# A two-layer hybrid decoder step with its inputs laid out on the host, both layers written out, and 128 plain indexer-page transfers per layer issued by POOL from page ids in registers

## The chip, the cores and the metric

The program runs on one core of a Trainium2 chip. The metric is the device time of one execution in microseconds (us); lower is better. PE is the matrix engine, DVE the vector engine, ACT the scalar engine, POOL the GpSimd engine, SP the engine that issues most transfers.

## What is computed (the reference, cut)

Two layers over 512 prompt tokens and 8 sample tokens (one for each of 8 sequences with 2048 past tokens in 16 pages of 128 tokens each).

```python
h = rms_norm(x, g_pre_mix); q, k, v, qi, ki, wi, xp = project(h, w_in, pos)
# indexer: score every key, keep the best (128 for the prompt, 256 for the samples)
s = einsum('bqhl,bqh->bql', relu(einsum('bqhd,bld->bqhl', qi, ki) * IDX_DIM**-0.5), wi)
# samples: ki is read from cache_idx_k[page_table] (8 x 2048 rows of 64), then the new key
_, sel = top_k(s, topk); a = softmax(q . k[sel]) @ v[sel]
m = pool_mixer(...)            # windowed means of xp, then w_pool
x = x + rms_norm(concat(a, m) @ w_out, g_post_mix)
g = h2 @ w_gate; c = conv_b + sum_j ext[j:j+T] * conv_w[j]      # ext = state_conv ++ g
x = x + rms_norm((gelu(c) * (h2 @ w_val)) @ w_down, g_post_ffn)
```

The kernel also returns the new keys, values, indexer keys and the pooling and convolution states.

## The kernel before

The program is written engine by engine, with semaphores by hand: each engine runs its own list, in order, and waits for counts. The activations stand transposed in on-chip memory: `xT` holds 8 tiles of 128 features x 520 tokens. All engines run `layer(l)` in a hardware loop over the two layers; inside, the gate/value tiles of the feed-forward part are a second hardware loop.

**Start.** SP loads the constants `C`, the page table `PT` and the token rows `x_rows`; PE turns the rows (lines 687 to 694), ACT copies them into `xT`. At the top of each layer SP loads nine small pieces of gains, taps and states (lines 508 to 517), and PE turns them (lines 748 to 754) before ACT can scale the first tile of `hT` (line 1158).

**First stage of a layer.** PE forms keys, values and indexer keys of five token tiles (line 765), while ACT and DVE form the token norms. Then come four indexer query tiles (line 725), 24 indexer products (line 828) laced with the pooling input tiles (line 837). DVE finds the best keys of the prompt in rounds of `MAX8` and `MATCH_REPLACE8` (lines 1529 and 1536); 52 of the steps are done before it turns to the samples (`EARLY_ROUNDS`, line 1581).

**Pages.** At the top of a layer POOL issues 64 indirect transfers (line 626), each of which gathers 128 rows of 512 bytes (two tokens a row) by the indices in `idxI` into `IK`:

```python
for j in range(64):                                                     # line 625
    nc.gpsimd.indirect_dma_start(IK[:, j, :], None, page_pairs,
        bass.IndirectOffsetOnAxis(ap=idxI[:, j // NPP, j % NPP:j % NPP + 1], axis=0)
    ).then_inc(pages_in.sem, 16)
```

PE waits for all of them after the 24 products (line 858: `pe.wait_ge(*pages_in(l, 16 * 64))`), turns them four at a time (line 862), ACT copies each group to `KIS` (line 1250), and PE multiplies it with the sample queries (line 854). Only when the last product is there (`sdot_mm`, line 1586) does DVE weigh the scores (line 1589) and sum them (line 1595). The threshold of the 256 best is then found bit by bit, DVE counting and PE adding (line 884), laced with the attention query tiles (line 725). PE's list is in order, so nothing behind line 858 starts before the last page is there.

**POOL's list in a layer**, in order: the 64 gathers; the pooling inputs times the norm (line 635); after the sample scores the window sums (lines 643 to 652); four cosine products (line 614); the list of chosen rows written out and read back (lines 662, 664); 16 + 16 gathers of keys and values (line 669); 8 residual adds (line 620); at the end of the feed-forward part 8 more. The next layer's gathers wait for the down tiles of this one and stand behind those 8 adds.

**Attention and output.** 32 units (a token tile and a head) go round PE, DVE and ACT (lines 984, 1733, 1275, 993, 1005), then the output projection, the feed-forward tiles in three products each (line 740), and the down projection. After each of the 22 gate tiles PE turns the last ten columns of `G` (line 1081) and ACT copies them for the new convolution state. At the program's end PE turns `xT` back into rows (line 1122), ACT copies them and SP writes them out.

Of the kernel before, what the change touches and what calls it, by code (L numbers as in the profile page):

```python
# [19 lines left out]
I32 = mybir.dt.int32  # L20
ALU = mybir.AluOpType
# [3 lines left out]
P = 128  # L25
# [101 lines left out]
EVACS = EVAC_DN + KD  # L127

# [3 lines left out]
CHUNK_DMAS = {0: 3, 1: 1, 2: 1, 3: 1, 4: 1, 5: 4, 6: 4, 7: 1, 8: 3, 9: 3, 10: 3, 11: 3}  # L132


def dmas_before(c):

    return sum(CHUNK_DMAS.get(i, 1) for i in range(c % 2, c + 1, 2))

# [8 lines left out]
def build(nc, A, O, scratch):  # L147
# [28 lines left out]
    with ctx:  # L176
# [24 lines left out]
        vec_rows = sb("vec_rows", [P, P])  # L201
        V = sb("V", [P, P])
        state_rows = sb("state_rows", [P, 512])
        prevs = sb("prevs", [P, 32])
        conv_T = sb("conv_T", [P, NF, 16])
# [8 lines left out]
        conv_rows = QQ[0:16, 0:D_FF]  # L214
# [14 lines left out]
        gpm = sb("gpm", [P, KD])  # L229
# [10 lines left out]
        CVO = QQ[32:42, 0:D_FF]  # L240
# [26 lines left out]
        POUT, POUT2 = QZ[0:15, 0, 0:512], QZ[0:NB, 1, 0:512]  # L267
# [4 lines left out]
        IK = yR[:, 0:64 * P].rearrange("p (j d) -> p j d", j=64)  # L272
        KG = yR[:, 0:16 * P].rearrange("p (j d) -> p j d", j=16)
        VG = yR[:, 2048:4096].rearrange("p (j d) -> p j d", j=16)
# [8 lines left out]
        KIS = moR[:, 0:1024].rearrange("p (a t) -> p a t", a=2)  # L283
# [7 lines left out]
        idxI = sb("idxI", [P, NB, NPP], I32)  # L291
# [29 lines left out]
        x_in = Signal("x_in", 0)  # L321
        x_turned = Signal("x_turned", 0)
        w_in_slot = [Signal("w_in_slot0", 16 * SLOT_DMAS[0]), Signal("w_in_slot1", 16 * SLOT_DMAS[1])]
        w_val_slot = [Signal(f"w_val_slot{u}", 16 * NF // 2) for u in range(2)]
        vec_in = Signal("vec_in", 16 * 9)
        pages_in = Signal("pages_in", 16 * 64)
        prep_mm = Signal("prep_mm", 1)
        prep_ev = Signal("prep_ev", 4)
        x_ready = Signal("x_ready", 16)
# [39 lines left out]
        pg_mm = Signal("pg_mm", 16)  # L369
        pg_ev = Signal("pg_ev", 16)  # L370
        sdot_mm = Signal("sdot_mm", 17)
# [16 lines left out]
        vg_in = Signal("vg_in", 16 * 16)  # L388
# [3 lines left out]
        pout_mm = Signal("pout_mm", 1)  # L392
        pout_ev = Signal("pout_ev", 1)
# [24 lines left out]
        co_mm = Signal("co_mm", NF)  # L418
        co_ev = Signal("co_ev", NF, 1)
        out_conv = Signal("out_conv", 16 * 2)  # L420
        out_sync = Signal("out_sync", 16 * 10, 1)
        y_mm = Signal("y_mm", 0)
        y_ev = Signal("y_ev", 0)
# [5 lines left out]
        pool_step = Signal("pool_step", 1)  # L429
# [9 lines left out]
        def gain(a, k):  # L439
            return V[:, 8 * a + k:8 * a + k + 1]  # L440
# [21 lines left out]
        def _(sp):  # L462
# [126 lines left out]
            with sp.Fori(0, DEPTH) as l:  # L589
                layer(l)  # L590
# [1328 lines left out]
```

## Time and profile before

| | us |
|---|---|
| median of 3 timed runs | 1708.46 |
| lowest and highest | 1699.88, 1721.88 |
| span of the profiled execution | 1881.7 |

The profile is one other execution; no time of it is given beyond its span, which is taken as its time. It is 173.2 us longer than the median of the timed runs. Times in rows are us from the span's start.

### The profile page before, as it was taken

The numbers are of one execution on the slowest core, as the hardware profiler recorded it, in microseconds if no ns is written. First come the engines' busy times: TensorE is split into PE (matmuls) and PEld (weight loads), VectorE is DVE, ScalarE is ACT, GpSimd is POOL, SyncE is SP. The second block draws the span as 40 slices with busy tenths as digits, with TensorE's granted clock in tenths as the row PEclk, the third lists the DMA queues.
The fourth block names the chain that finished last, engine by engine and source line by source line (L and its number), as shares of the span: only waits on it lengthen the run. The fifth ranks groups of instructions, "written<-read, shape, count | busy, mean of one in ns | idle before, by whom it ended". The sixth has DMA issues, their size and how long they took to land.

```text
span 1881.7 us, 29237 instructions
## 1 busy us (share of the span) xinstructions
PE 1567.8 (83%) x10216; PEld 1330.8 (71%) x10216; DVE 850.0 (45%) x1731; ACT 482.0 (26%) x867; POOL 272.5 (14%) x260
## 2 busy tenths in 40 slices
PE   5369967748979999999862999766698999999996
PEld 3146644426969999999830758543487999998996
DVE  1003875624375555642210268753334655557221
ACT  4011301313342222332120132023234322224221
POOL 3710020150020000000176002004102000000002
PEclk8579977657989999999965996957678999999997
DMA  5112101010223333323311211011002233332331
GB/s 163 53 59 59 24 6 53 6 41 1 68 57 90 90 93 95 92 77 93 97 46 44 82 24 23 6 54 32 15 23 68 68 90 92 94 92 73 93 96 46
DMA packets 189622, 116.45 MB, mean 62 GB/s; under 512 B 25716, under 2 KB 184908, under 8 KB 189306
## 3 DMA queue, kind: packets, MB, share of 16 engines
q1 hardware_dynamic: 183246, 102.50, 19.7%
q0 software_dynamic: 6272, 12.63, 2.4%
q8 instruction: 58, 0.95, 0.2%
q14 instruction: 46, 0.38, 0.1%
HBM read 111.30 MB, written 4.44 MB: 62 GB/s over the span
## 4 chain that ended last, share of the span: by engine, by line
PE 72%; issue 12%; DVE 7%; ACT 3%; another core or an unknown queue 2%; DMA 1%; POOL 1%; DVEq 1%; SPq 0%; ACTq 0%; POOLq 0%
PE ps L740 44%; PE ps L725 6%; PE ps L765 4%; PE ps L837 3%; PE ps L984 2%; PE ps L1005 2%; PE ps L828 2%; PE ps L993 1%; POOL xT L620 1%; PE ps L854 1%; PE ps L712 1%; PE ps L788 1%; PE ps L1031 1%; DVE TS L1451 1%
## 5 line engine op out<-in xcount | busy, mean ns | idle before, releaser
L740 PE MATMUL ps<-moR_r,W_r 128*128 128x260 f32 x1408 | 284.8, 284 | 0.0
L740 PEld LDWEIGHTS ps<-moR_r,W_r 128*128 128x128 f32 x1408 | 219.0, 190 | 0.0
L620 POOL TENSOR_TENSOR xT<-xT,moR 128x520 f32<-128x520 f32 x32 | 45.6, 1462 | 1031.9 <-DVE moR L1468 1031.9
L740 PE MATMUL ps<-hT_r,QZC_r 128*128 128x260 f32 x896 | 183.9, 287 | 0.0
L725 PE MATMUL ps<-hT,W 128*128 128x260 f32 x576 | 163.4, 431 | 0.0
L765 PE MATMUL ps<-W,hT 128*128 128x328 f32 (+1 forms) x160 | 81.2, 609 | 94.5 <-issue 91.6
L740 PE MATMUL ps<-moR_r,QZC_r 128*128 128x260 f32 x704 | 148.5, 293 | 12.1 <-DVE hT_r L1810 11.8
L740 PE MATMUL ps<-moR_r,SQ_r 128*128 128x260 f32 x704 | 143.7, 285 | 0.0
L740 PEld LDWEIGHTS ps<-hT_r,QZC_r 128*128 128x128 f32 x896 | 142.4, 194 | 0.0
L740 PE MATMUL ps<-hT_r,SQ_r 128*128 128x260 f32 x704 | 141.4, 282 | 0.0
L765 PEld LDWEIGHTS ps<-W,hT 128*128 128x128 f32 (+1 forms) x160 | 33.4, 223 | 139.3 <-issue 129.4
L626 POOL DMA_INDIRECT yR<-in_cache_idx_k,idxI x128 | 122.0, 953 | 63.2 <-issue 63.1
L725 PEld LDWEIGHTS ps<-hT,W 128*128 128x128 f32 x576 | 114.0, 208 | 18.2 <-issue 1.3
L740 PEld LDWEIGHTS ps<-moR_r,QZC_r 128*128 128x128 f32 x704 | 110.3, 192 | 16.3 <-DVE hT_r L1810 15.8
L1132 ACT ACTIVATE moR<-ps 128x512 f32<-128x512 f32 (+4 forms) x128 | 65.1, 510 | 213.5 <-PE ps L740 156.7
L740 PEld LDWEIGHTS ps<-moR_r,SQ_r 128*128 128x128 f32 x704 | 108.2, 188 | 0.5
L740 PEld LDWEIGHTS ps<-hT_r,SQ_r 128*128 128x128 f32 x704 | 108.5, 188 | 0.0
L1132 ACT ACTIVATE QZC_r<-W 128x1024 fp32r<-128x1024 f32 (+1 forms) x56 | 69.4, 1243 | 101.1 <-DMA W<-in_w_val 51.7
L993 PE MATMUL ps<-C,moR 128*128 128x128 f32 x160 | 39.5, 356 | 62.1 <-DVE moR L1743 37.7
L1852 DVE TENSOR_TENSOR SEL<-ps,rstd 128x520 f32<-128x520 f32 x44 | 30.8, 700 | 131.8 <-PE ps L740 124.8
L993 PEld LDWEIGHTS ps<-C,moR 128*128 128x128 f32 x160 | 22.6, 174 | 90.6 <-issue 80.4
L1733 DVE SCALAR_TENSOR_TENSOR moR<-SEL,ps 128x256 f32<-128x256 f32 (+2 forms) x48 | 26.6, 554 | 124.6 <-remote 65.4
(328 smaller groups left out, 3063.0 us busy)
## 6 DMA issues: line engine op xcount, KB each, us to landing
W<-in_w_gate SPq DMA_DIRECT2D x44, 512.0 KB, 3.9
W<-in_w_val SPq DMA_DIRECT2D x44, 512.0 KB, 3.9
W<-in_w_down SPq DMA_DIRECT2D x16, 1408.0 KB, 7.0
W<-in_w_in SPq DMA_DIRECT2D x8, 1024.0 KB, 5.6
W<-in_w_in SPq DMA_DIRECT2D x16, 256.0 KB, 4.2
W<-in_w_out SPq DMA_DIRECT2D x16, 256.0 KB, 4.1
W<-in_w_out SPq DMA_DIRECT2D x8, 512.0 KB, 5.1
yR<-in_x_prompt SPq DMA_DIRECT2D x1, 2048.0 KB
```

The lines of the kernel that those rows point to most:

```text
L620: nc.gpsimd.tensor_tensor(xT[:, k, :], xT[:, k, :], mo[:, k, :], ALU.add).then_inc(x_ready.sem, 1)
L626: nc.gpsimd.indirect_dma_start(IK[:, j, :], None, page_pairs, bass.IndirectOffsetOnAxis(ap=idxI[:, j // NPP, j % NPP:j % NPP + 1], axis=0) ...
L725: last = mm(ps[:, 2 * (g % 2) + f, 0:HT], lhsT(k), rhs[:, k, f * HT:(f + 1) * HT], start=(k == 0), stop=(k == nk - 1))
L740: last = mm(ps[:, 2 * (g % 2) + f, 0:HT], w(k), x(k)[:, f * HT:(f + 1) * HT], start=(k == 0 and n == 0), stop=(k == nk - 1 and n == 2))
L765: last = mm(ps[0:m, bank, 0:KVW], hT[:, k, t * P:t * P + m], wkv[:, k, :], start=(k == 0), stop=(k == KD - 1))
L828: mm(ps[:, 4 + d % 2, 0:P * (t + 1)], qiT[rows, h // 2, t * P:(t + 1) * P], kiT[rows, 0:P * (t + 1)], start=True, stop=True).then_inc(dot_ ...
L837: last = mm(ps[:, 2 * (t % 2) + f, 0:HT], pair_w(3 + t // 2)[:, k, t % 2 * P:(t % 2 + 1) * P], hT[:, k, f * HT:(f + 1) * HT], start=(k == ...
L984: mm(ps[:, i % 3, 0:P * (t + 1)], qT[rows, h % 4, t * P:(t + 1) * P], kT[rows, 0:P * (t + 1)], start=True, stop=True).then_inc(qk_mm.sem, 1)
L993: last = turn(ps[:, 4 + i % 2, kt * P:(kt + 1) * P], ARP[:, i % 4, kt * P:(kt + 1) * P], ident)
L1005: last = mm(ps[64 * n:64 * n + 64, 6 + t % 2, j * P:(j + 1) * P], NAT[:, kt, 200 + 64 * n:264 + 64 * n], ART[:, i % 2, kt * P:(kt + 1) * P ...
L1132: return nc.scalar.activation(out, in_, ACT.Copy)
L1852: tt(halves(G[:, u, 2:522]), main(0), halves(rstd[:, :]), ALU.mult).then_inc(gate_ev.sem, 1)
```

## The change

Parts, all in one diff of some 900 lines:

- The host hands over the inputs in the order in which the chip holds them (`laid_out`): `xT` ready turned, gains, taps and biases as columns `vecs` and states `convs` for both layers, each weight block as one run per partition, each page of indexer keys turned (`idx_pages`: 64 x 128), and keys and values beside each other (`kv_rows`: rows of 256). `returned` turns outputs back on the host. So PE's turns at lines 692, 748, 754, 862, 902, 904, 1081 and 1122 go, with ACT's copies after them. Each weight chunk is one transfer (before, 1 to 4).
- Pages: 128 plain transfers per layer, issued by POOL, each of one page, to 64 partitions x 512 bytes. POOL reads the page id from `PT` into a register for each. PE then makes the 64 products at once.
- Keys and values come in 16 gathers of 256 elements instead of 32 of 128.
- The new convolution state is copied by POOL behind each gate tile, and DVE waits for that copy before it writes the buffer again.
- The outer loop over the layers is written out twice on each engine.

```diff
         @block.gpsimd
-            gp.wait_ge(tables.sem, 3)
-            gp.wait_ge(x_turned.sem, KD)
+            gp.wait_ge(tables.sem, 1)
...
             def layer(l):
-                wait_alone(gp, *tile_done(l, 0))
-                for j in range(64):
-                    nc.gpsimd.indirect_dma_start(
-                        IK[:, j, :], None, page_pairs,
-                        bass.IndirectOffsetOnAxis(ap=idxI[:, j // NPP, j % NPP:j % NPP + 1], axis=0)
-                    ).then_inc(pages_in.sem, 16)
+                if l:
+                    wait_alone(gp, *tile_done(l, 0))
+                else:
+                    gp.wait_ge(const_in.sem, 32)
+                with gp.Fori(0, NB) as b:
+                    for j in range(NPG):
+                        page = gp.value_load(PT[0:1, bass.ds(b, 1), j:j + 1], min_val=0, max_val=N_PHYS - 1)
+                        g = j % 2
+                        gp.dma_start(IK[64 * g:64 * g + 64, bass.ds(b, 1), j // 2, :],
+                                     A["idx_pages"][l, bass.ds(page, 1)].rearrange("o d r -> d o r")
+                                     ).then_inc(pages_in.sem, 16)
...
-                for dst, rows, s in ((KG, k_rows, kg_in), (VG, v_rows, vg_in)):
-                    for b in range(NB):
-                        for t in range(2):
-                            nc.gpsimd.indirect_dma_start(
...
+                for j in range(2 * NB):
+                    nc.gpsimd.indirect_dma_start(
+                        KVG[:, j, :], None, kv_rows,
...
                 add_updates(l, 0)
+                def conv_kept(i, u):
+                    wait_alone(gp, *gate_ev(l, i + 1))
+                    out = CVO[:, i:i + 1, :] if isinstance(i, int) else CVO[:, bass.ds(i, 1), :]
+                    nc.gpsimd.tensor_copy(out, G[:, u:u + 1, 512:522]).then_inc(co_ev.sem, 1)
...
-            with gp.Fori(0, DEPTH) as l:
+            for l in range(DEPTH):
                 layer(l)
...
         @block.tensor
-                pe.wait_ge(*pages_in(l, 16 * 64))
-                for g in range(16):
-                    pe.wait_ge(*(dot_relu(l, 24) if g < 2 else pg_ev(l, g - 1)))
-                    for i in range(4):
-                        last = turn(ps[:, 4 + g % 2, i * P:(i + 1) * P], IK[:, 4 * g + i, :], ident)
-                    last.then_inc(pg_mm.sem, 1)
...
+                pe.wait_ge(*pages_in(l, 16 * NB * NPG))
+                pe.wait_ge(*qib_ev(l, 5))
+                for b in range(NB):
+                    for j in range(NPP):
+                        q = NPP * b + j
+                        last = mm(ps[:, 6 + q // 32, 16 * (q % 32):16 * (q % 32) + 16], IK[:, b, j, :], qib[:, b, :],
+                                  start=True, stop=True)
+                    last.then_inc(sdot_mm.sem, 1)
...
-                    turn(ps[0:10, 6 + u, 0:P], G[:, u, 512:522], ident).then_inc(co_mm.sem, 1)
...
         @block.sync
+            sp.dma_start(vecs[:, :, :], A["vecs"].rearrange("l p n -> p l n")).then_inc(norm_in.sem, 16)
+            for i in range(2):
+                sp.dma_start(xT[:, 4 * i:4 * i + 4, :], A["xT"][:, 4 * i:4 * i + 4, :]).then_inc(x_in[i].sem, 16)
+            early = CO["cosT"][0]
+            sp.dma_start(C[:, 0:early], A["consts"][:, 0:early]).then_inc(norm_in.sem, 16)
+            sp.dma_start(W[:, 0, 0:KD * KVW], A["w_kv"][0]).then_inc(w_in_slot[0].sem, 16)
+            sp.dma_start(C[:, early:], A["consts"][:, early:]).then_inc(const_in.sem, 16)
+            sp.dma_start(PT[:, :, :].rearrange("p b j -> p (b j)"),
...
+            for k in range(0, KD, 2):
+                wait_alone(sp, *x_ready(DEPTH, k + 2))
+                sp.dma_start(O["yT"][:, k:k + 2, :], xT[:, k:k + 2, :]).then_inc(y_out.sem, 16)
```

POOL's list at the top of a layer, before (`ISA` rows are register work and semaphore waits):

```order
L676 UNCONDITIONAL_BRANCH
L676 ISA
L626 DMA yR<-in_cache_idx_k,idxI 128x128 x64
L454 ISA x2
L635 ISA
L635 TENSOR_TENSOR XPb<-XPb,rstd 128x512
```

And in the changed kernel, the first layer (`yR` holds `IK`; two of the 16 pages of the loop's body, which runs 8 times):

```order
L579 UNCONDITIONAL_BRANCH
L579 ISA
L581 TENSOR_LOAD PT
L581 ISA x2
L583 ISA
L583 DMA yR<-in_idx_pages 64x128
L581 ISA
L581 TENSOR_LOAD PT
L581 ISA x2
L583 ISA
L583 DMA yR<-in_idx_pages 64x128
```

Sixty-four transfers that stood back to back have become 128, each with a register load and four rows of register work ahead of it.

PE's list behind the 24 products, before (the last four of these rows recur to the sixteenth group):

```order
L846 REGISTER_ALU
L847 MATMUL ps<-wdiag,C 128x64
L858 ISA
L860 ISA
L862 MATMUL ps<-C,yR 128x128 x4
L860 ISA
L862 MATMUL ps<-C,yR 128x128 x4
L865 ISA
L851 ISA
L854 MATMUL ps<-qib,moR 128x16 x4
```

And in the changed kernel:

```order
L792 MATMUL ps<-QQ,C 128x32
L795 MATMUL ps<-wdiag,C 128x64
L803 MATMUL ps<-qib,yR 128x16 x64
L807 MATMUL ps<-qib,kiT 8x64
L814 MATMUL ps<-C,sTok 64x128 x2
```

The turns are gone, and the 64 products stand directly behind the wait for the pages.

## Rows read from the trace of the kernel before

**Rows 1.** The page: busy time, and the chain of work that ended last.

```profile
span 1881.7 us, 29237 instructions
PE 1567.8 (83%) x10216; PEld 1330.8 (71%) x10216; DVE 850.0 (45%) x1731; ACT 482.0 (26%) x867; POOL 272.5 (14%) x260
PE 72%; issue 12%; DVE 7%; ACT 3%; another core or an unknown queue 2%; DMA 1%; POOL 1%; DVEq 1%; SPq 0%; ACTq 0%; POOLq 0%
```

**Rows 2.** The two key stages: us, PE, PEld, DVE, ACT, POOL busy, PEclk, DMA, GB/s.

```profile
44.90:112.00 67.10, 21.36 (x41) 10.77 (x40) 0.40 (x3) 1.28 (x3) 46.05 (x49) 0.56 0.16 48
963.00:1033.00 70.00, 20.70 (x33) 7.33 (x32) 1.31 (x2) 1.14 (x2) 47.84 (x51) 0.53 0.16 48
```

**Rows 3.** Timeline, key stage of layer 0 and attention of both layers.

```profile
53.51 3.22 PE L765 MATMUL ps<-W,hT 128*128 128x328 f32 x6
...
65.20 0.70 PE L765 MATMUL ps<-W,hT 128*128 128x328 f32 x1 [2.10 <-issue]
...
414.11 0.56 DVE L1733 SCALAR_TENSOR_TENSOR moR<-SEL,ps 128x384 f32<-128x384 f32 x1 [24.09 <-remote]
...
1325.54 0.55 DVE L1733 SCALAR_TENSOR_TENSOR moR<-SEL,ps 128x384 f32<-128x384 f32 x1 [22.73 <-remote]
```

**Rows 4.** The chain in order of time: query tiles and sample scores, both layers.

```profile
121.20 14.24 PE ps L725 x64
...
242.25 1.67 DVE moR L1589 x8
...
1037.99 14.24 PE ps L725 x64
...
1160.32 0.34 DVE moR L1589 x2
```

**Rows 5.** Timeline of PE, page section of layer 0, first and last.

```profile
211.11 1.09 PE L862 MATMUL ps<-C,yR 128*128 128x128 f32 x8
...
214.35 0.96 PE L854 MATMUL ps<-qib,moR 128*128 128x16 f32 x8
...
232.95 0.28 PE L869 MATMUL ps<-qib,kiT 64*8 64x64 f32 x2
```

**Rows 6.** POOL's groups by line and shape: xcount, busy, mean ns, idle before.

```profile
L626 POOL DMA_INDIRECT yR<-in_cache_idx_k,idxI x128 | 122.0, 953 | 63.2 <-issue 63.1
...
L664 POOL DMA_DIRECT2D IDX<-slot_lists x2 | 1.9, 932 | 3.5 <-DMA slot_lists<-SQ 3.5
L662 POOL DMA_DIRECT2D slot_lists<-SQ x2 | 1.3, 633 | 107.3 <-DVE SQ L1719 107.3
```

**Rows 7.** Timeline: POOL's gathers and SP's small loads.

```profile
3.61 0.30 SPq L508 DMA_DIRECT2D vec_rows<-in_g_pre_mix  x1
4.10 0.29 SPq L508 DMA_DIRECT2D vec_rows<-in_g_post_mix  x1
...
25.14 1.09 POOL L626 DMA_INDIRECT yR<-in_cache_idx_k,idxI  x1 [24.70 <-issue]
...
30.33 0.97 POOL L626 DMA_INDIRECT yR<-in_cache_idx_k,idxI  x1 [0.30 <-issue]
```

**Rows 8.** Timeline, start of the program.

```profile
14.92 1.09 PE L692 MATMUL ps<-C,yR 128*128 128x128 f32 x4 [14.92 <-DMA yR<-in_x_sample]
...
37.50 1.18 PE L701 MATMUL ps<-C,TS 128*128 128x1 f32 x10 [0.54 <-issue]
```

**Rows 9.** Timeline, start of layer 1.

```profile
936.03 9.97 POOL L620 TENSOR_TENSOR xT<-xT,moR 128x520 f32<-128x520 f32 x8 [397.92 <-DVE moR L1468]
...
944.23 0.73 ACT L1158 ACTIVATE hT<-xT,gpm 128x520 f32<-128x520 f32 x1
...
954.45 1.18 PE L701 MATMUL ps<-C,TS 128*128 128x1 f32 x10 [0.59 <-issue]
```

**Rows 10.** Timeline, end of the program.

```profile
1861.14 9.95 POOL L620 TENSOR_TENSOR xT<-xT,moR 128x520 f32<-128x520 f32 x8 [402.09 <-DVE moR L1468]
...
1878.77 0.30 SPq L596 DMA_DIRECT2D out_y_sample<-yR  x1
```

**Rows 11.** The turn behind each gate tile: duration in ns, min/median/max.

```profile
L1081 PE MATMUL ps<-C,SEL x44: 270/270/273, 552.1 to 1718.6; 128*10 128x128 f32 x44
```

More of the change, by code:

```diff
@@ L127 @@
 EVACS = EVAC_DN + KD
+NVEC = 124
 C_WO, C_GV = 8, 12
@@ L131 @@
 CHUNKS = C_DN + KD
-CHUNK_DMAS = {0: 3, 1: 1, 2: 1, 3: 1, 4: 1, 5: 4, 6: 4, 7: 1, 8: 3, 9: 3, 10: 3, 11: 3}
 def dmas_before(c):
-    return sum(CHUNK_DMAS.get(i, 1) for i in range(c % 2, c + 1, 2))
+    return c // 2 + 1
 SLOT_DMAS = (dmas_before(CHUNKS - 2), dmas_before(CHUNKS - 1))
@@ L744, in layer @@
             def layer(l):
-                pe.wait_ge(*vec_in(l, 16 * 9))
-                pe.wait_ge(*co_ev(l, 0))
-                turn(ps[:, 7, 0:124], vec_rows[0:124, :], ident[0:124, 0:124])
-                rows = NB * POOL_BUF
-                for g in range(4):
-                    mm(ps[:, 7, P + 8 * g:P + 8 * g + 8], state_rows[0:rows, g * P:(g + 1) * P],
-                       const("wsel", rows)[:, 8 * g:8 * g + 8], start=True, stop=True)
-                for i in range(NF):
-                    last = turn(ps[:, 6, 16 * i:16 * i + 16], conv_rows[:, i * P:(i + 1) * P], ident[0:16, 0:16])
-                last.then_inc(prep_mm.sem, 1)
                 arrived(l, 0)
@@ L900, in layer @@
                 pe.wait_ge(*rot_used(l, 8))
-                for g in range(4):
-                    turn(ps[0:15, 6, g * P:(g + 1) * P], XPb[:, g, 512:527], ident)
-                for g in range(4):
-                    last = turn(ps[0:NB, 7, g * P:(g + 1) * P], XS[:, g, :], ident)
-                last.then_inc(pout_mm.sem, 1)
                 arrived(l, 7)
@@ L1109, in layer @@
                 along_tokens(l, 3)
-            with pe.Fori(0, DEPTH) as l:
+            for l in range(DEPTH):
                 layer(l)
-            for n in range(10):
-                t, half = divmod(n, 2)
-                m = P if t < NT else NB
-                if n == 0:
-                    pe.wait_ge(*x_ready(DEPTH, KD))
-                if n >= 4:
-                    pe.wait_ge(y_ev.sem, n - 3)
-                for i in range(4):
-                    last = turn(ps[0:m, n % 4, i * P:(i + 1) * P], xT[:, 4 * half + i, t * P:t * P + m], ident)
-                last.then_inc(y_mm.sem, 1)
         @block.scalar
         def _(act):
-            for signal in (evac, so_ev, co_ev):
+            for signal in (evac, so_ev):
                 act.sem_inc(signal.sem, 1)
@@ L1132, in copy @@
                 return nc.scalar.activation(out, in_, ACT.Copy)
-            for k in range(KD):
-                act.wait_ge(x_turned.sem, k + 1)
-                b = 2 * (k % 2)
-                copy(xT[:, k, 0:SEQ], ps[:, b, :])
-                copy(xT[:, k, SEQ:TOK], ps[:, b + 1, 0:NB]).then_inc(x_ready.sem, 1)
             def roots(l, n):
@@ L1414, in layer @@
                 roots(l, 3)
-            with act.Fori(0, DEPTH) as l:
+            for l in range(DEPTH):
                 layer(l)
-            for n in range(10):
-                t, half = divmod(n, 2)
-                act.wait_ge(y_mm.sem, n + 1)
-                dst = x_rows[:, t, :] if t < NT else xs_rows
-                m = P if t < NT else NB
-                copy(dst[0:m, 512 * half:512 * half + 512], ps[0:m, n % 4, :]).then_inc(y_ev.sem, 1)
         @block.vector
```

332 lines of the change are left out of this document (144 added, 188 removed).

## The prediction

> **What bounds the kernel now.** I read the page first. PE is busy 83% of the span and makes 72% of the chain that ended last; DVE has 7% of it, and 12% is "issue", time in which an engine waited for nothing that the profile shows [rows 1]. So a saving counts where PE waits, and a new wait counts where PE stands in it.
>
> I looked for the idle time next, with the busy time by stretch and the timeline. A key product takes 0.54 us in a row of six (3.22 us); a little later each stands alone, with 2.10 us of "issue" before it [rows 3]. Both key stages have this: in 67.1 us PE is busy 21.4, in 70.0 us 20.7 [rows 2]. At 0.54 us a product and 0.25 us for the twelve small ones, the work in these stretches is some 18.5 and 18 us, so 48.6 and 52 us are empty. DVE has gaps of 24.09 and 22.73 us in the attention of the two layers [rows 3]. Each lies in or behind a train of POOL's gathers. The four sum to 147 us, and the profiled execution is 173.2 us longer than the median of the timed runs. I therefore take them as belonging to the profiled execution: 1881.7 - 147 = 1735, within 2% of 1708.46. From here on I work with stages as they would be without these gaps, and set the difference against the median.
>
> Last I read the chain in order of time. DVE takes up the sample scores at 242.25, which is 121.05 us after the query tiles begin at 121.20; in layer 1 it is 1160.32 - 1037.99 = 122.3 us [rows 4]. It has 52 steps of the prompt's search to do before, so PE's page section hides behind DVE: from 211.11 to 232.95 PE turns and multiplies pages, and is done 9 us before DVE comes [rows 5]. The turns' removal is worth nothing by itself, and late pages cost nothing until this cover is used up. Everything behind is exposed: PE's list is in order, so behind its wait stand the sample scores, the turned scores for DVE, the bit counts laced with the query tiles, and the attention.
>
> **What the change saves.**
> - Start. The token sums stand at 37.50, and PE's first turn waited for rows until 14.92 [rows 8]. With `xT` ready, gains and `xT` come first (about 2.4 MB; estimate 10 us, from the 14.92 that constants and rows took), ACT forms a tile per about 1.15 us, eight tiles, one step behind: sums at 20. Saved 17.5.
> - Layer 1. The first residual add starts at 936.03, yet ACT's first scaled tile is at 944.23, behind turned gains; sums at 954.45 [rows 9]. With the gains there, ACT follows the first add (1.25 us each): first tile at 937.5, sums at 947.5 to 949. Saved 5.5.
> - End. Adds run from 1861.14 to 1871.1; the turned rows leave until 1878.77, and the span ends at 1881.7 [rows 10, 1]. Now tiles leave as they are added: last one out at 1871.1 plus some 3.5. Saved 7.
> - 44 turns of gate tiles at 0.27 us on PE [rows 11]. About half lies beside waits for ACT and DVE: 5. The pooling state's turns, and the products that waited for several transfers of a chunk: 5 together, a guess between 0 and 10. POOL's copy in place of ACT's is hidden, since POOL is idle there; DVE's new wait for it would cost if the copy of ten columns took as long as a whole tile's products, and an add of 520 columns takes POOL 1.25 us [rows 9].
> - 16 gathers fewer for keys and values, 20 us of POOL beside the prompt's attention: nothing in the timed runs.
>
> Sum: 40 us, with ends 25 and 55.
>
> **What the change adds.** POOL has to issue 128 transfers where it issued 64. Before, a gather took POOL 953 ns [rows 6] and the next came 0.30 us later [rows 7], 1.25 us each. Now let p be POOL's time from one page to the next.
>
> The transfer itself: the plain transfer of L662 took POOL 633 ns, L664 took 932 [rows 6]; a page has 64 pieces of 512 bytes, half the number of a gather's, so I take 0.63, plus the gap of 0.30: 0.93. The registers: each page has a TENSOR_LOAD and four rows of register work. Two of SP's small loads start 0.49 us apart, of which the transfer takes 0.30 [rows 7], so the wait, registers and dispatch take 0.19 us; four rows make 0.72 at 0.18 each. No row here shows a TENSOR_LOAD. Its least is that of another register row, 0.18. Its most is a round trip: POOL stood 1.74 us (3.5 for two) ahead of L664 until the list had been written [rows 6]. Reading a word of on-chip memory into a register is a round trip without a transfer's set-up, so I take the middle, 0.9. The register chain is then 0.72 + 0.9 = 1.62 us. I take it that it runs ahead while POOL's other part makes up the transfer before: eight adds of POOL, each behind a wait of its own, took 9.97 us, 1.25 each, with no gap [rows 9]. So p = max(0.93, 1.62) = 1.62. Ends: 0.93 (registers fully covered) and 0.93 + 0.72 + 1.74 = 3.4 (nothing covered).
>
> How long may the pages take? Layer 0: POOL starts them when constants and page table are in; they stand behind `xT` and the key weights now, some 5 MB, 19 us by the same rate (before, the first gather went at 25.14 [rows 7]). The key stage without its gaps takes 121.20 - 37.50 - 48.6 = 35 us, so the query tiles start at 20 + 35 = 55 and DVE comes at 55 + 121 = 176. The 64 products, in rows of 8 for 0.96 us or 0.12 each [rows 5], take 8 us, up to 15 at a PE that has just stood idle; with the scores' turning and the new keys' products I want the pages 20 us before DVE: at 156. Room 156 - 19 = 137. Layer 1: POOL starts behind its eight adds at 946; the stage takes 1037.99 - 954.45 - 52 = 31.5, so the query tiles start at 979, and the room is 979 + 101 - 946 = 134. With 2 us for the last page to land, the stall is 2 x (128p + 2) - 271 = 256p - 267. At p = 1.62: 148 us, 74 in each layer. The pages then land at about 228, and PE stands idle from the end of its 24 products.
>
> Total: 1708 - 40 + 148 = **1816 us**. Without the gathers' gaps of the key stages the profiled execution would be about 1882 - 147 - 40 + 148 = 1843.
>
> **A price from the skill.** The Trainium skill, "DMA: Bandwidth & Descriptors", section "Latency and other measured facts", gives a `tensor_load` a floor of about 600 ns. No row here shows one. By it the register chain would be 1.32 us, the stall 71 and the total 1739: that is the third case below, at the edge of no change.
>
> **The rivals.**
> 1. *Registers hide (faster).* If POOL's registers cost less than the transfer's make-up, p is 0.93 to 1.04 and no stall is left: 128 x 0.93 = 119 us against a room of 134. Then 1708 - 40 = 1668. The place is POOL's loop, and the point is p = 1.20, where the stall eats the 40 us. For it: 0.19 us for SP's whole register part [rows 7]. Against it: a load has to come back before the address can be formed, and it is twice as many transfers.
> 2. *In between (within 2%).* p from 1.07 to 1.33 gives 1675 to 1741; at 1.25 us, as the gathers had, 53 of stall and 1721.
> 3. *The gaps are real.* If the empty stretches of [rows 2, 3] are in the timed runs too, and come from indirect gathers, plain pages take away some 100 us in the key stages, and half of the attention's. Then even p = 1.62 gives about 1816 - 100, near no change. Against it: the profiled execution is 173 us longer than timed ones.
> 4. *The pages don't wait for POOL but for memory.* 128 pages of 32 KB are 4.2 MB; beside 4.2 MB as before this decides nothing. It is no case of its own.
> 5. *Worse than forecast.* Registers and make-up follow each other, p = 2.5 to 3.4: stall 373 to 603, or 2041 to 2271.
>
> **Chances.** Forecast, p from 1.33 to 2.3 (1741 to 1990): 0.61. Rival 5: 0.12. Rivals 2 and 3 within 2%: 0.14. Faster, by rival 1 or 3: 0.13. Two per cent is about what a measurement of this kernel can tell from no change. The range 1690 to 1990 leaves out rival 1's better half and rival 5. Slower by over 2%: 0.73.
>
> **What would show it.** Right: POOL's page transfers 1.6 us apart in both layers, the last at about 224 and 1153; PE without work from its 24 products to line 803 in both layers, released by a page; DVE behind it; first key product before 15 us; last add to the end under 5 us. Wrong if the transfers stand 0.9 to 1.1 us apart, or if the pages have landed when PE comes and DVE still ends the wait; or if the empty stretches of the key stages are gone and the profiled execution comes out below 1840 though p is as forecast. A page distance over 2.5 us would say that POOL's two parts don't overlap.

## The result and the profile after

| | before | changed |
|---|---|---|
| median of 4 timed runs, us | 1705.72 | 1768.53 |
| lowest and highest, us | 1699.88, 1721.88 | 1766.17, 1772.92 |
| span of the profiled execution, us | 1881.7 | 1766.3 |

The ratio is 1.0353 with a 95% interval of 1.0302 to 1.0404: the change makes the kernel slower, by 60 us against the 1708.46 that the forecast started from (62.8 between the two medians here), where 108 were forecast. The profiled span of the changed kernel lies 2.2 us below the median of its timed runs, while that of the kernel before lies 176 us above (1881.7 against 1705.72). So the two spans must not be compared. Single executions far above the others occur with the kernel before: beside the last group of experiments one of 23 timed ones took 1958.93 us, where the others took 1702 to 1727.

The page, to be read beside [rows 1]: its span and busy lines, and the chain.

```profile
span 1766.3 us, 27679 instructions
PE 1485.6 (84%) x9902; PEld 1293.0 (73%) x9902; DVE 850.8 (48%) x1729; ACT 429.5 (24%) x751; POOL 264.3 (15%) x399
PE 61%; issue 13%; DVE 9%; POOL 7%; POOLq 6%; DMA 2%; ACT 1%; DVEq 0%; SPq 0%; ACTq 0%
```

POOL and its queue are now 13% of the chain, against 1% before. The view of the waits says where (engine, what waits, for whom: us in all, times, longest):

```profile
PE ps L803 <- DMA yR<-in_idx_pages: 107.5, 2, 57.9
DVE moR L1479 <- PE ps L807: 103.2, 2, 55.7
```

PE waits twice for pages and DVE twice for PE. What counts for the time is DVE's row: as long as DVE still has steps of the prompt's search to do, late pages cost nothing. It loses 47.5 us in the first layer and 55.7 in the second, 103.2 together; 148 were forecast.

The timeline of POOL, the pages of both layers, start to start (us of start, us busy, what, idle before):

```profile
20.00 0.72 POOL L583 DMA_DIRECT2D yR<-in_idx_pages  x1 [19.36 <-issue]
21.38 0.55 POOL L583 DMA_DIRECT2D yR<-in_idx_pages  x1 [0.67 <-issue]
...
25.26 0.52 POOL L583 DMA_DIRECT2D yR<-in_idx_pages  x1 [0.78 <-issue]
26.56 0.52 POOL L583 DMA_DIRECT2D yR<-in_idx_pages  x1 [0.77 <-issue]
...
188.59 0.52 POOL L583 DMA_DIRECT2D yR<-in_idx_pages  x1 [0.77 <-issue]
189.22 4.60 POOL L589 TENSOR_TENSOR XPb<-XPb,rstd 128x512 f32<-128x512 f32 x4
...
890.90 3.74 POOL L583 DMA_DIRECT2D yR<-in_idx_pages  x7
894.99 0.53 POOL L583 DMA_DIRECT2D yR<-in_idx_pages  x1 [0.34 <-issue]
896.36 0.52 POOL L583 DMA_DIRECT2D yR<-in_idx_pages  x1 [0.85 <-issue]
```

A page every 1.30 us, of which POOL is busy for 0.52 and idle for 0.77. The 128 take 168.6 us from first to last (188.59 - 20.00, 1.33 each with the loop's turns); 1.36 in layer 1. The row at 890.90 says more: seven transfers stand back to back there, 0.53 us each, behind the eight residual adds. The list had run ahead by seven pages while POOL added. So the 0.77 us are not part of the transfer, they are the list's.

The timeline of PE and of DVE about the wait of layer 0:

```profile
140.52 0.43 PE L795 MATMUL ps<-wdiag,C 8*128 8x64 f32 x2
190.59 27.49 PE L803 MATMUL ps<-qib,yR 128*128 128x16 f32 x128 [49.63 <-DMA yR<-in_idx_pages]
218.01 0.38 PE L807 MATMUL ps<-qib,kiT 64*8 64x64 f32 x2
```

```profile
170.22 0.68 DVE L1426 MATCH_REPLACE8 SEL<-M,SEL 128x512 f32<-128x512 f32 x1
218.42 1.67 DVE L1479 SCALAR_TENSOR_TENSOR moR<-ps,wbc 128x128 f32<-128x128 f32 x8 [47.52 <-PE ps L807]
```

The last page lands at 190.6, and then come 27.49 us of products, where [rows 5] had 0.12 us a record, 15 for 128 (the 64 products of a layer are 128 records, two for each). The busy time by stretch shows the clock (us, PE, PEld, DVE, ACT and POOL busy, granted clock, DMA share, GB/s):

```profile
130.00:140.00 10.00, 10.00 (x29) 4.56 (x29) 7.29 (x20) 2.97 (x5) 3.79 (x8) 1.00 0.09 26
141.00:190.00 49.00, 0.00 (x0) 0.00 (x0) 29.75 (x80) 1.11 (x7) 20.11 (x38) 0.51 0.15 47
190.60:200.00 9.40, 9.40 (x45) 9.40 (x45) 0.00 (x0) 0.00 (x0) 3.42 (x4) 0.50 0.01 2
```

Full clock (2.4 GHz) until the wait, half of it (1.2) in the wait and in the block behind it.

Last, the start, the layer's turn and the end, beside [rows 8 to 10]:

```profile
24.03 1.99 PE L657 MATMUL ps<-C,TS 128*128 128x1 f32 x10
...
893.17 1.99 PE L657 MATMUL ps<-C,TS 128*128 128x1 f32 x10
```

```profile
879.11 11.84 POOL L571 TENSOR_TENSOR xT<-xT,moR 128x520 f32<-128x520 f32 x8 [144.59 <-DVE moR L1355]
...
1752.93 9.94 POOL L571 TENSOR_TENSOR xT<-xT,moR 128x520 f32<-128x520 f32 x8 [144.59 <-DVE moR L1355]
```

The token sums stand at 24.0 instead of 37.5, at the layer's turn 14.1 us behind the first add instead of 18.4, and the program ends 13.4 us behind the start of its last adds instead of 20.6.

### The profile page after: what moved, and what is told of

It reads as the page before. It is cut to its first block, busy times and chain, and to the rows that moved or that the text cites. A ratio compares the mean times of both kernels' runs of the same rounds, so it can differ in the third digit from the quotient of the medians.

```text
span 1766.3 us, 27679 instructions
## 1 busy us (share of the span) xinstructions
PE 1485.6 (84%) x9902; PEld 1293.0 (73%) x9902; DVE 850.8 (48%) x1729; ACT 429.5 (24%) x751; POOL 264.3 (15%) x399
## 4 chain that ended last, share of the span: by engine, by line
PE 61%; issue 13%; DVE 9%; POOL 7%; POOLq 6%; DMA 2%; ACT 1%; DVEq 0%; SPq 0%; ACTq 0%
PE ps L696 48%; POOL yR L583 4%; POOLq L581 4%; PE ps L803 3%; POOLq L583 2%; POOL yR L616 2%; PE ps L936 2%; PE ps L917 1%; PE ps L681 1%; POOL xT L571 1%; DVE yR L1495 1%; DVE candI L1526 1%; PE ps L926 1%; DVE moR L1355 1%; PE ps L961 1%
## 5 line engine op out<-in xcount | busy, mean ns | idle before, releaser
L583 POOL DMA_DIRECT2D yR<-in_idx_pages x256 | 134.0, 524 | 227.1 <-issue 227.1
L696 PE MATMUL ps<-moR_r,QZC_r 128*128 128x260 f32 x704 | 146.7, 290 | 13.3 <-DVE hT_r L1700 12.8
L803 PE MATMUL ps<-qib,yR 128*128 128x16 f32 x256 | 55.0, 374 | 107.5 <-DMA yR<-in_idx_pages 107.5
L803 PEld LDWEIGHTS ps<-qib,yR 128*128 128x128 f32 x256 | 54.8, 333 | 107.8 <-DMA yR<-in_idx_pages 107.8
L1046 ACT ACTIVATE moR<-ps 128x520 f32<-128x520 f32 (+4 forms) x96 | 46.1, 480 | 204.7 <-PE ps L696 173.3
L1338 DVE TENSOR_TENSOR TS<-TS,SQ 128x520 f32<-128x520 f32 x40 | 31.6, 789 | 110.5 <-ACT SQ L1082 108.9
L624 POOL COPY QQ<-SEL 128x10 f32 x44 | 9.8, 222 | 495.6 <-DVE SEL L1742 495.6
L696 PE MATMUL ps<-yR_r,QZC_r 128*128 128x260 f32 x384 | 81.3, 295 | 0.0
```

The lines of the kernel that those rows point to most:

```text
L583: gp.dma_start(IK[64 * g:64 * g + 64, bass.ds(b, 1), j // 2, :], A["idx_pages"][l, bass.ds(page, 1)].rearrange("o d r -> d o r")).then_inc ...
L696: last = mm(ps[:, 2 * (g % 2) + f, 0:HT], w(k), x(k)[:, f * HT:(f + 1) * HT], start=(k == 0 and n == 0), stop=(k == nk - 1 and n == 2))
L803: last = mm(ps[:, 6 + q // 32, 16 * (q % 32):16 * (q % 32) + 16], IK[:, b, j, :], qib[:, b, :], start=True, stop=True)
L1046: return nc.scalar.activation(out, in_, ACT.Copy)
L1338: tt(SUM[:, :], (SUM if k >= 2 else SQ[:, 0])[:, :], squares_at(n, k), ALU.add).then_inc(sq_used.sem, 1)
```

## The experiments

All are the changed kernel with one edit, unless said otherwise. They were timed in three groups of four, each beside the kernel before, which took 1710.45, 1710.79 and 1709.57 us. Ratios are to the kernel before of the same group; a distance is the time from the start of one page transfer to the start of the next.

**Page numbers written in the program** (what this leaves out: the samples' scores are made from the wrong pages).

```diff
-                        page = gp.value_load(PT[0:1, bass.ds(b, 1), j:j + 1], min_val=0, max_val=N_PHYS - 1)
-                                     A["idx_pages"][l, bass.ds(page, 1)].rearrange("o d r -> d o r")
+                                     A["idx_pages"][l, 10 * j:10 * j + 1].rearrange("o d r -> d o r")
```

> The changed kernel, but each page transfer reads a page whose number is written in the program, so no page id is read (the pages of a sequence are the wrong ones). Theory A (POOL's distance of 1.30 us from page to page is the chain of register work: load, checks, address): the distance falls to 0.55 to 0.9 us, the pages are there before 140 us, and DVE's two waits for the sample scores (47.5 and 55.7 us in the changed kernel's profile) go: 1768 - 103 = about 1665 us. Theory B (the distance is the transfer itself, its make-up and a fixed pause, whatever the id comes from): the distance stays at 1.2 to 1.3 us and the time at about 1765.

Measured: 1666.6 us, ratio 0.9754 (0.9712 to 0.9797). POOL's first stretch of pages:

```profile
19.85 6.55 POOL L582 DMA_DIRECT2D yR<-in_idx_pages  x12
...
139.27 27.45 PE L802 MATMUL ps<-qib,yR 128*128 128x16 f32 x128 [1.38 <-ACT wbc L1045]
```

The distance is 0.55 us (6.55 / 12), and no wait of DVE for the sample scores is left in the profile. Theory B falls. 1768.5 - 1666.6 = 102 us is the price of the ids, as DVE's 103.2 said. The block of products takes 27.45 us here too, with only 1.38 us of idle time before it: the half clock does not need the long wait.

**The id read and checked, but not used** (again the wrong pages).

```diff
-                        page = gp.value_load(
+                        gp.value_load(
-                                     A["idx_pages"][l, bass.ds(page, 1)]
+                                     A["idx_pages"][l, 10 * j:10 * j + 1]
```

> The changed kernel with the page id read and checked as before, but not used: each transfer reads a page whose number is written in the program (so the wrong pages). It splits theory A. If the load and its check are most of the chain, the distance stays at 1.1 to 1.3 us, with a stall of 25 to 50 us a layer, 1710 to 1765 us. If forming the address from the register is most of it, the distance falls to 0.7 to 0.9 and the time to about 1665. Theory B: no change, about 1765.

Measured: 1736.22 us (2 runs), ratio 1.0161 (1.0104 to 1.0217), distance 1.20 us:

```profile
24.46 0.52 POOL L583 DMA_DIRECT2D yR<-in_idx_pages  x1 [0.68 <-issue]
25.66 0.52 POOL L583 DMA_DIRECT2D yR<-in_idx_pages  x1 [0.68 <-issue]
```

Of the 0.75 us that the ids add to a page (1.30 - 0.55), load and check are 0.65 and forming the address from the id is 0.10. This run reads the same wrong pages as the one before, so it is not the choice of pages that made that one's distance short.

**Without the range check of the id.**

```diff
-                        page = gp.value_load(PT[0:1, bass.ds(b, 1), j:j + 1], min_val=0, max_val=N_PHYS - 1)
+                        _, (page,) = nc.values_load_multi_w_load_instructions(
+                            PT[0:1, bass.ds(b, 1), j:j + 1], (mybir.EngineType.Pool,), min_val=0, max_val=N_PHYS - 1,
+                            skip_runtime_bounds_check_because="the page table holds numbers of pages")
```

> The changed kernel without the range check of each page id: two rows of register work less per page. Theory A with my 0.18 us a row: distance 1.30 - 0.36 = 0.94 us, the last page at 20 + 120 + 2 = 142 us, the products done before DVE comes at 171: about 1665 to 1680 us. If the rows are cheap and the load is nearly all of the chain: distance 1.15 to 1.25 us, 1710 to 1750. Theory B: about 1765.

Measured: 1712.38 us, ratio 1.0005 (0.9974 to 1.0036). The distance is 1.055 us, so the check cost 0.24, two rows of 0.12, not of 0.18. The time is far above my expectation though the distance is only 0.11 above it:

```profile
159.60 27.49 PE L805 MATMUL ps<-qib,yR 128*128 128x16 f32 x128 [19.45 <-DMA yR<-in_idx_pages]
```

The last page is there at 159.6; DVE would come at 170, but the block takes 27.5. I had written the block off again. DVE waits 17.4 us in the first layer and 25.1 in the second.

**Eight ids by one load.**

```diff
+                    for a in range(0, NPG, 8):
+                        _, ids = nc.values_load_multi_w_load_instructions(
+                            PT[0:1, bass.ds(b, 1), a:a + 8], (mybir.EngineType.Pool,), min_val=0, max_val=N_PHYS - 1)
+                        for j, page in enumerate(ids, a):
```

> The changed kernel with eight page ids read by one load, each checked by itself: one load per eight pages instead of one per page. Theory A with the load as most of the chain (0.6 to 0.9 us of 1.30): distance 0.6 to 0.8 us on average, no stall left, about 1665 us. If the rows of register work are most of it: distance about 1.1 to 1.2, 1700 to 1740 us. Theory B: about 1765.

Measured: 1683.29 us, ratio 0.9855 (0.981 to 0.9899).

```profile
132.92 5.02 POOL L585 DMA_DIRECT2D yR<-in_idx_pages  x8 [2.98 <-issue]
140.70 5.03 POOL L585 DMA_DIRECT2D yR<-in_idx_pages  x8 [2.76 <-issue]
```

7.8 us for eight, 0.97 each: more than the 0.6 to 0.8 that I expected, since the sixteen rows of checks stay (8 x 0.24 = 1.9 of the pause of 2.8 to 3.0). Still, 0.33 us less a page was worth 85 us of time. DVE still waits 14.4 us in the two layers together.

**A semaphore for each sequence's pages.**

```diff
-                pe.wait_ge(*pages_in(l, 16 * NB * NPG))
                 pe.wait_ge(*qib_ev(l, 5))
                 for b in range(NB):
+                    pe.wait_ge(*pages_in[b](l, 16 * NPG))
```

> The changed kernel with a semaphore for each sequence's 16 pages: PE makes the 8 products of a sequence when its pages are there, not all 64 when the last page is. It asks how much of DVE's wait is the block of products behind the last page (27.5 us in the changed kernel, at a granted clock of 0.50). If the products add to the wait, only the last 8 (3.4 us) stay behind the last page: 24 us less in each layer, 1768 - 48 = 1720 us. If the pages alone set the wait and the products are covered, no change: 1768. The loop over the sequences is written out here, which may take a few us more off.

Measured: 1686.72 us, ratio 0.9868 (0.9794 to 0.9942), 82 us off instead of 48.

```profile
139.56 23.82 PE L803 MATMUL ps<-qib,yR 128*128 128x16 f32 x112 [1.29 <-ACT wbc L1046]
170.00 3.60 PE L803 MATMUL ps<-qib,yR 128*128 128x16 f32 x16 [6.62 <-DMA yR<-in_idx_pages]
```

The block behaves as expected: only 3.6 us of it stand behind the last page. The other 34 us are a second effect of my edit. The loop over sequences had to be written out, its counter left the addresses of the load and of the transfer, and the distance fell to 1.14 us. (1.30 - 1.14) x 128 = 20 us a layer, 40 together; 6 are lost again behind the last add (below, at the end of **All three**). So this run mixes causes; the profile separates them.

**The page issue put back: 64 gathers of 128 rows, from the turned pages.**

```diff
-                        page = gp.value_load(...)
-                        gp.dma_start(IK[64 * g:64 * g + 64, bass.ds(b, 1), j // 2, :],
+                for j in range(64):
+                    nc.gpsimd.indirect_dma_start(
+                        IK[:, j // NPP, j % NPP, :], None, page_rows,
+                        bass.IndirectOffsetOnAxis(ap=idxI[:, l, j // NPP, j % NPP:j % NPP + 1], axis=0)
```

> The changed kernel with the page issue put back: 64 gathers of 128 rows per layer from the turned pages, by row numbers that DVE works out once, all else as changed. Theory A (the page issue is the whole loss, the rest of the change saves 40 to 45): 64 x 1.25 = 80 us from 20 us on, the pages are there at 102, no wait of DVE for the sample scores: 1665 us, the same as with fixed ids. Rival: the gathers themselves hold the other engines up (the empty stretches of the kernel before's profile are in the timed runs too): then 1700 or more, and only plain transfers give 1665. In the profile I expect the empty stretches back behind a train of gathers, with a span some 100 us over the timed runs; if the span is 1665 too, they were not the gathers'.

Measured: 1666.74 us, ratio 0.9742 (0.9673 to 0.981), profiled span 1663.4.

```profile
101.14 0.95 POOL L583 DMA_INDIRECT yR<-in_idx_pages,idxI  x1 [0.30 <-issue]
...
143.28 27.25 PE L804 MATMUL ps<-qib,yR 128*128 128x16 f32 x128 [1.38 <-ACT wbc L1047]
```

With the issue as before, all the rest of the change is worth 44 us, and the 128 plain transfers with ids in registers cost the 102 us on top. The gathers hold nobody up here: PE waits only 1.38 us before its block, and for ACT; DVE does not wait for the sample scores, and the profile has no empty stretch.

**Half of the pages issued by SP** (16 before its wait for the key products, 48 behind the weights of the pooling input).

```diff
+                pages(sp, l, (NB // 2, NB // 2 + 1), pages_sp)
                 wait_alone(sp, *kv_mm(l, 5))
                 load(2)
...
+                pages(sp, l, (NB // 2 + 1, NB), pages_sp)
```

> The changed kernel with the pages of four sequences issued by POOL and those of the other four by SP (16 before its wait for the key products, 48 behind the weights of the pooling input), ids read the same way. Theory A (the chain of register work on one engine is the bound, and engines have it each for themselves): POOL's last page at 20 + 64 x 1.3 = 104 us, SP's at about 130, no wait left: 1665 us. If SP's chain is slower, or its weights come late behind the pages: 1680 to 1720. If the pages are bound by something both share (the transfers themselves): about 1765.

Measured: 1698.05 us, ratio 0.9928 (0.9894 to 0.9962).

```profile
19.74 20.07 SPq L447 DMA_DIRECT2D yR<-in_idx_pages  x16
48.45 37.51 SPq L478 DMA_DIRECT2D W<-in_w_pairs  x3
86.94 67.33 SPq L447 DMA_DIRECT2D yR<-in_idx_pages  x48
```

SP needs 1.40 us a page in the long stretch (67.33 / 48), about as long as POOL, whose pages stay 1.30 apart while SP issues too: each engine has its own chain. I had put SP's last page at about 130 us; the third of the weight loads ahead goes out only at 86, and the last page at 154. By that DVE waits 11.95 us in layer 0 and 14.6 in layer 1.

**The page table as the first transfer.**

```diff
+            sp.dma_start(PT[:, :, :].rearrange("p b j -> p (b j)"),
+                         A["page_table"].rearrange("b j -> (b j)").partition_broadcast(P)).then_inc(pt_in.sem, 16)
             sp.dma_start(vecs[:, :, :], A["vecs"].rearrange("l p n -> p l n")).then_inc(norm_in.sem, 16)
```

> The changed kernel with the page table as SP's first transfer and with a semaphore of its own, so that neither POOL nor DVE waits for the constants behind it. POOL's start in layer 0 moves from 20 us to about 4, so the last page and DVE's scores come 14 to 16 us earlier; DVE no longer holds the token sums up (they stand at 24.0 us in the changed kernel, 20 was forecast), which by itself gives nothing while pages set the end. 1768 - 15 = about 1753 us. If the page table is slow in itself (13.6 us by the chain), POOL starts at 14 and 1763 is left.

Measured: 1761.33 us, ratio 1.0302 (1.0227 to 1.0377), profiled span 1755.3, 11 below that of the changed kernel. The last page is issued at 174.5 instead of 188.6. The token sums stand at 21.11, 2.9 us earlier. DVE takes up the scores 14.2 us earlier in layer 0 (204.25 against 218.42), as expected, but of that 11 are left in the span at the end, and 7 between the medians. Where the rest goes was not looked into.

**All three: eight ids by one load, a semaphore a sequence, the page table first.**

> The changed kernel with plain page transfers kept and three edits together: eight page ids by one load, a semaphore for each sequence's pages (PE multiplies as they come), and the page table loaded first. The theory (register chain, then block of products, then late start) says that no wait of DVE for the sample scores is left, as with the gathers of turned pages, and that the token sums come some 4 us earlier, as in the kernel with the page table first: 1667 - 4 = 1663 us. Rival: the batched loads' pause (2.8 us per eight) still leaves the last pages late in layer 1, 1670 to 1680.

Measured: 1664.71 us (6 runs), ratio 0.973 (0.9692 to 0.9768). No wait of DVE for the sample scores is left. It beats both kernels, and lies within the noise of the kernel with gathers of turned pages (1666.74).

DVE's wait for the sample scores (both layers, from the profiles) and the time go together over all these runs. The changed kernel has 103.2 us and 1768.53:

| run | DVE's wait, us | less by | median less by |
|---|---|---|---|
| page table first | 96.7 | 6.5 | 7.2 |
| id not used | 71.4 | 31.8 | 32.3 |
| no range check | 42.4 | 60.8 | 56.2 |
| half by SP | 26.6 | 76.6 | 70.5 |
| eight ids by one load | 14.4 | 88.8 | 85.2 |
| a semaphore a sequence | 10.9 | 92.3 | 81.8 |
| numbers in the program | 0 | 103.2 | 101.9 |
| gathers of turned pages | 0 | 103.2 | 101.8 |
| all three | 0 | 103.2 | 103.8 |

One thing runs against it. From the end of POOL's last add to the end of the program it is 3.1 to 3.4 us in the changed kernel and in five of these runs, and 8.4 to 9.7 in the runs with half by SP, a semaphore a sequence, gathers, and all three. No view shows what these 5 to 6 us are spent on.

**The kernel before, once more.**

> The kernel before, once more, with a profile. Its first profiled execution was 173 us longer than the timed runs, with 147 us of it in four empty stretches, while the changed kernel with 64 gathers per layer had a profiled span of 1663.4 for 1667 timed and no empty stretch. Theory 1: the stretches belong to the kernel before (hardware loops over the layers, fetched while gathers run) and come only under the profiler: span again about 1880. Theory 2: they belonged to that one execution: span now about 1710.

Measured: 1712.01 us, profiled span 1702.8. Theory 2: the empty stretches belonged to the first execution. The same stretch as the first row of [rows 2], with the block of pages behind it:

```profile
44.90:112.00 67.10, 64.16 (x277) 48.12 (x276) 13.28 (x25) 9.21 (x22) 49.55 (x51) 1.00 0.36 107
...
130.00:150.00 20.00, 20.00 (x59) 9.55 (x60) 14.84 (x38) 6.38 (x13) 1.27 (x1) 1.00 0.01 1
...
162.00:186.00 24.00, 24.00 (x119) 24.00 (x119) 21.46 (x59) 5.61 (x10) 0.00 (x0) 0.50 0.01 1
```

PE is busy for 64.2 of the 67.1 us instead of 21.4. From the token sums to the first query tile it is 22.4 us in layer 0 (39.91 to 62.28) and 20.7 in layer 1:

```profile
871.01 1.18 PE L701 MATMUL ps<-C,TS 128*128 128x1 f32 x10 [0.54 <-DVE TS L1451]
...
891.69 14.29 PE L725 MATMUL ps<-hT,W 128*128 128x260 f32 x64
```

And the page section, at a clock of 1.00 in the first profile, runs at 0.50 from 158 us on. It ends after DVE has come:

```profile
189.32 1.67 DVE L1589 SCALAR_TENSOR_TENSOR moR<-ps,wbc 128x128 f32<-128x128 f32 x8 [5.86 <-PE ps L869]
```

**The kernel before with its loop over the layers written out.**

```diff
-            with pe.Fori(0, DEPTH) as l:
+            for l in range(DEPTH):
```

> The kernel before with the loop over the two layers written out on each engine, nothing else. It takes one part of the change by itself: I gave it no price; the 44 us that the rest of the change saves (1711 to 1667) were put to start, layer turn, end and turns. If that is right, 1700 to 1711 us. If the loop was worth something, at the layer's turn above all, up to 15 us less. In the profile: if the empty stretches came from the hardware loop they are gone, and the span is near the timed runs.

Measured: 1703.93 us, ratio 0.996 (0.9929 to 0.999). The loop is worth some 7 us by this ratio, 2 to 12 by its interval. Writing it out is one part of the change, so these microseconds may lie within the 44 that the rest of the change saves.

**A wide product behind every fourth page product** (on the kernel with gathers; the wide products' results are not used; PE's wait for the last of the 24 products' results, `dot_relu`, stands ahead of the block here and not behind it).

```diff
+                        if j % 4 == 3:
+                            mm(ps[:, 5, 0:HT], ident, hT[:, 0, 0:HT], start=True, stop=True)
```

> The kernel with gathers of turned pages, and with a product of 260 columns, whose result is not used, behind every fourth of the 64 page products. It asks why the block of page products runs at a granted clock of 0.50 even where PE hardly waits before it (27.3 us for 128 records, against 0.12 us a record in the kernel before, at a clock of 1.00 and laced with turns). If what PE does in the block sets the clock (16 columns a product), the wide ones keep it at 1.00: 15.4 + 16 x 0.5 = about 24 us for the block, and the time stays at 1667. If the wait of 1.4 us before it is enough, or the weights of the pages, the block takes 43 us at 0.50 and ends 12 us after DVE is there in each layer: about 1690.

Measured: 1687.97 us, one run, without a ratio.

```profile
142.94 1.86 PE L805 MATMUL ps<-qib,yR 128*128 128x16 f32 x8 [1.33 <-issue]
144.64 1.22 PE L808 MATMUL ps<-hT,C 128*128 128x260 f32 x2
```

The block runs at 0.50 throughout and takes 41 us; DVE waits 13 us in each layer, as expected for this case. So wide products between do not bring the clock back. That narrow ones play no part is not shown, since most of the block is still narrow. In all the runs whose block is shown here the clock has fallen by 139 to 158 us, after PE has hardly stood still for over 100 us: in the changed kernel's family at about the end of the 24 products, in the kernel before in the middle of its page section. What lowers it was not settled.

## Why the prediction was right, and where its sizes were off

**The bound.** Right. PE's list waits for the last page, DVE takes up the samples some 121 us after the query tiles begin, and what the pages need beyond this cover is lost. The table of DVE's waits above bears this out over nine runs. The forecast was slower by 108 us; it is slower by 60.

**The empty stretches.** Taking them as belonging to the profiled execution was right; the repeated profile settles it (span 1702.8). Their cause stays open. They were larger than I took them: in the repeated profile the way from the token sums to the query tiles is 22.4 and 20.7 us, where I was left with 35 and 31.5 after taking out the gaps. And reading the page section from that execution was a mistake that I didn't see: after 67 us with PE two thirds idle, PE had its full clock there, and in a normal run it has not.

**The sum.** Its formula was a stall of 256p - 267. Three of its terms were mis-sized (the 271 is 311 us from the first page to DVE's arrival, less 20 in each layer for the block):

| term | forecast | measured | effect on the stall |
|---|---|---|---|
| first to last page by p, both layers | 256 x 1.62 = 415 us | 168.6 + 172.1 = 341 (p 1.33 and 1.36) | 74 less |
| pages there to scores there, a layer | 20 us | 28 | 16 more |
| first page to DVE's arrival, both layers | 157 + 154 us | 150.9 + 146.4 | 14 more |

148 - 74 + 16 + 14 = 104, and DVE shows 103.2. In the last row DVE is ready at 170.9 instead of 176 in layer 0 (218.42 - 47.52), and in layer 1 it would come 120 us behind the query tiles, as in the forecast, but those begin 26 us behind the first page instead of 33: the key stages were shorter than I had taken them.

The errors had different signs, and that is luck. With only p set right the formula gives a stall of 74 us and 1708 - 40 + 74 = 1742, at the edge of no change; that the kernel came out clearly slower is owed to the two terms that I had too small.

**The step that failed is p.** I took four rows of register work at 0.18 us, a load of 0.9, and both as beside the transfer's 0.93. The chain in order of time of the changed kernel shows one page (start, us, what; POOLq is POOL's list, and where the list waits for the load the chain shows the transfer before, busy on POOL):

```profile
100.21 0.06 POOLq L581
100.27 0.32 POOL yR L583
100.58 0.03 issue
100.62 0.15 POOLq L581
100.77 0.03 issue
100.80 0.02 POOLq L581
100.82 0.03 issue
100.85 0.08 POOLq L583
100.93 0.03 issue
100.96 0.03 POOLq L583
100.99 0.51 issue
```

From 100.27 to 100.62 the list waits for the load, 0.35 us. The rows of register work take 0.34 with 0.03 between them, and then the list stands for 0.51 us at the transfer itself. The experiments agree by differences: 1.295 with all, 1.20 without the id in the address (0.10), 1.055 without the check (0.24), 1.14 without the loop's counter (0.16; the chain of that run has 0.10 of it at the line of the load and check, 0.04 at the transfer's rows), 0.55 with neither load nor check nor id. That leaves 1.20 - 0.24 - 0.55 = 0.41 for the load with its dispatch. So the list spends 0.5 us at a transfer (I had it at nothing beside the registers), the rest is about half of what I took (0.8 against 1.62), and the two errors went opposite ways. That POOL's other part overlaps was right: seven transfers stood ready behind the adds.

The Trainium skill's floor for a `tensor_load` ("DMA: Bandwidth & Descriptors", "Latency and other measured facts", about 600 ns) is above the 0.35 to 0.41 measured here for a load from on-chip memory, and the measurement decides. The p of 1.32 that I formed with it hits the measured one, and the 1739 us from it does not hit 1768, for want of the block and the cover. It is a right number for a wrong split.

**The block behind the last page.** I put it at 8 us, and allowed up to 15 of my 20 at a PE that has stood idle. The 8 came from a misreading: 0.12 us is one record of [rows 5], and 64 products are 128 records, 15.4 us at that pace. It takes 27.5, at a granted clock of 0.50, idle before or not.

**The savings.** 40 forecast, 44 measured between the medians (1710.8 to 1666.7 with the issue put back), but not from where I said. The repeated profile of the kernel before and that of the kernel with the gathers lie 39.4 us apart (1702.8 and 1663.4), stage by stage:

| stretch | saved, us | forecast |
|---|---|---|
| start of the program to DVE's arrival at the sample scores, layer 0 | 11.7 | 17.5 |
| DVE's wait for the scores, both layers | 11.7 | nothing |
| scores to the residual adds behind the attention, both layers | 10.4 | 5, with the chunks |
| from these to the adds behind the feed-forward part, both layers | 0.7 | 5 |
| those adds to DVE's arrival in layer 1 | 2.5 | 5.5 |
| last adds to the end | 2.4 | 7 |

At the start the token sums come 15.1 us earlier (24.79 against 39.91; DVE stands at the page table behind the constants), and 3 of it are gone at the query tiles (50.14 against 62.28). At the layer's turn it is 4.5 at the token sums, and 2 are lost likewise. The end is 7.4 shorter in the changed kernel (13.4 against 20.8, as forecast), but only 2.4 in the one with the gathers, by the unexplained time behind its last add. The page turns were priced at nothing and took DVE's 5.9 us in each layer with them. To the 44 turns of the gate tiles I gave 5 us, but the whole feed-forward part, with all that changed in it, became only 0.7 shorter. So the sum came out near 40 by luck.

**The rivals.** Registers hidden: no, p was above its 1.20. In between: no, though p came to its upper edge of 1.33; the block and the cover lifted the time over it. The gaps real: no. Registers and transfer one behind the other: in part, for the 0.5 us that the list spends at a transfer.

**What would have shown it.** The distance was 1.3, between my mark for right (1.6) and that for wrong (0.9 to 1.1); the last page at 188.6 instead of 224; PE empty from its 24 products to line 803 in both layers, as written; first key product at 12.8; 3.4 us from the end of the last add to the end. The profile came out below 1840, which I had named as a sign against me: it was the execution before that was out of line.

## What to carry to other kernels

Count what an engine's list spends per transfer, not only what the transfer takes: with an id read, checked and put into an address in a hardware loop it was 1.3 us a page on POOL and 1.4 on SP, 0.55 with the address in the program, and 1.25 for a gather that moves two pages. Where many small transfers feed one consumer, set its wait to the piece that it needs next, and load the ids in groups: with the page table loaded first, this took the whole loss back (1768.5 to 1664.7).

Where a profiled span is far from the timed runs, profile it again before sizes are read from it, since the state of the engines, the clock among them, goes with it.

## What was not expected of the hardware

- The half clock over the page block in the executions shown here but the first profile, 0.215 us a record against 0.12, also with wide products between; the cause is open.
- One profiled execution of the kernel before was 173 us longer than its timed runs, with empty stretches of 2.1 us between single products, and the next one was not.
- Writing the loop out, so that its counter left the addresses of the load and of the transfer, saved 0.16 us a page.
- In five of the runs on the changed kernel (half by SP, a semaphore a sequence, gathers without and with wide products, all three) 8.4 to 9.7 us lie between the end of the last add and the end, in the others 3.1 to 3.4; the cause is open.
